# A chunked gated-attention layer on eight cores: a running total kept in a row of the gates, and a new order of the beginning

## What was changed

Slots of zeros now stand first, and each slot has a mark (`real`, 0 or 1) by which its gates are multiplied where they are split. From the third pair on (`CARRIED`) the total is not completed by matmuls in the bank: VectorE takes it out of row 0 of the bank and of the gates (`total`), ScalarE and VectorE split it into row 0 of `gate_hi` and `gate_lo`, and the triangle `carried`, whose row 0 is all ones, adds it to all rows. The first pair's key products start with the weights' high part. There are 28 warming products in place of 12. The first six outer products go to the banks of the gates, and the keys of the second pair to the banks of the outer products. Three additions of squares move from GpSimd to VectorE, and the order of loads, splits and products in the first pairs is another. The load of a mask and of ring unit 3 wait for what their memory is now used for.

```diff
-WARMING = 12
+WARMING = 28
...
+        CARRIED = 2
+
+        def rows_carried(p, i):
+
+            return 2 * (p - CARRIED) + i + 1
...
+        def bank_of_key(p, i):
+
+            return BANKS_G[i] if p == 1 else BANKS_K[i]
+
+        IN_Z = 6
+
+        def bank_of_outer(n):
+
+            return (BANKS_Z if n < IN_Z else BANKS_G)[n % 2]
...
             load_keys(4)
+            load_keys(6)
             sp.dma_start(b_gate[:, :], gate_bias).then_inc(bias_loaded, 16)
-            load_keys(6)
+            load_xT(1)
             sp.dma_start(const_in[:, :], const_small).then_inc(const_loaded, 16)
-            load_xT(1)
             load_x(1)
             load_x(0)
+            load_x(2)
             for p in range(PAIRS):
                 if p + 2 <= PAIRS:
                     load_xT(p + 2)
-                    load_x(p + 2)
+                if p + 3 <= PAIRS:
+                    load_x(p + 3)
+            for u in range(3):
+                load_unit(u)
+            sp.wait_ge(a_done, PAIRS + 1)
             sp.dma_start(future[:, :, :], future_mask).then_inc(future_loaded, 16)
-            for u in range(4):
-                load_unit(u)
+            sp.wait_ge(row_lo_done, rows_carried(PAIRS - 1, 1))
+            load_unit(3)
...
             def first_keys(k):
 
+                pe.wait_ge(wk_hi_done, k + 1)
+                for i in range(NT):
+                    for l in (xT_hi[0], xT_lo[0]):
+                        pe.matmul(ps[:, BANKS_K[i], :], l[:, k, tok(i)], wk_hi[:, k, :],
+                                  start=k == 0 and l is xT_hi[0], stop=False)
                 pe.wait_ge(wk_lo_done, k + 1)
                 for i in range(NT):
-                    ins = key_rows(0, i, k)
+                    ins = pe.matmul(ps[:, BANKS_K[i], :], xT_hi[0][:, k, tok(i)], wk_lo[:, k, :], start=False,
+                                    stop=k == KD - 1)
                     if k == KD - 1:
                         ins.then_inc(k_done, 1)
 
             def keys(p, i, first=0, end=KD):
 
-                pe.wait_ge(key_done, 2 * (p - 1) + i + 1)
+                if p == 2:
+                    pe.wait_ge(key_done, i + 1)
+                elif p > 2:
...
+                if p < CARRIED:
+                    add_gates(i, after, p == 0 and i == 0, r_done)
+                else:
+
+                    pe.wait_ge(row_lo_done, rows_carried(p, i))
+                    pe.wait_ge(decayed, 2 * p + i)
+                    add_gates(i, carried, True, r_done)
...
+                if n < 2:
+                    pe.wait_ge(z_ready, NT + n + 1)
+                elif IN_Z <= n < IN_Z + 2:
+                    pe.wait_ge(key_done, NT + n - IN_Z + 1)
...
             low_rank(0)
             for k in range(KD):
                 first_keys(k)
-                if k == 1:
+                if k == 2:
                     gates(0)
-                if k == 2:
+                if k == 3:
                     first_sums()
-            low_rank_high(1)
+            low_rank(1)
+            keys(1, 0, 0, 4)
+            gates(1)
             decays(0, 0)
-            low_rank_low(1)
-            keys(1, 0, 0, 2)
-            gates(1)
-            keys(1, 0, 2, 4)
+            keys(1, 0, 4)
             decays_passed(0, 0)
             decays(0, 1)
-            keys(1, 0, 4)
-            keys(1, 1, 0, 2)
+            keys(1, 1, 0, 4)
             decays_passed(0, 1)
-            keys(1, 1, 2)
-
-            for p in range(1, PAIRS):
-                if p == 1:
+            keys(1, 1, 4)
+
+            for c in range(3):
+                outer(0, c)
+            decays(1, 0)
+            low_rank(2)
+            decays_passed(1, 0)
+            decays(1, 1)
+            for c in range(3, 6):
+                outer(0, c)
+            outer(0, 6)
+            gates(2)
+            outer(0, 7)
+            for p in range(2, PAIRS):
+                keys(p, 0)
+                if p == 2:
+                    low_rank(p + 1)
+                    decays(p, 0)
+                else:
                     decays(p, 0)
                     low_rank(p + 1)
-                else:
-                    keys(p, 0, 0, 4)
-                    decays(p, 0)
-                    keys(p, 0, 4)
-                decays_passed(p, 0)
+                keys(p, 1, 0, 4)
                 decays(p, 1)
-                if p > 1:
-                    low_rank(p + 1)
-                    keys(p, 1)
-                    if p < PAIRS - 1:
-                        decays_passed(p, 1)
-                if p > 1:
-                    gates(p + 1)
+                keys(p, 1, 4)
+                gates(p + 1)
                 for c in range(KD):
                     outer(p - 1, c)
...
                 act.wait_ge(gate_done, gates_parts(p, i))
-                if p == PAIRS:
-                    act.wait_ge(r_done, 2 * PAIRS)
+                if p >= CARRIED:
+                    act.wait_ge(r_done, 2 * p)
                 elif p > 0:
                     act.wait_ge(r_summed, 2 * p)
-                hi(gate_hi[:, part, :], gate[:, part, :]).then_inc(gate_hi_done, 1)
+                act.activation(gate_hi[:, part, :], gate[:, part, :], ACT.Copy, scale=real[:, p:p + 1])\
+                    .then_inc(gate_hi_done, 1)
+
+            def row_hi(p, i):
+                act.wait_ge(gate_lo_done, gates_parts(p))
+                act.wait_ge(total_done, rows_carried(p, i))
+                hi(gate_hi[0:1, i, :], total_row[:, :]).then_inc(row_hi_done, 1)
...
-            for n in range(2):
-                pool.wait_ge(xT_squared, n + 1)
-                add_squares(4 * n, 4 * n + 2)
-            pool.wait_ge(squares_added, 2)
-            add_squares(0, 4)
             pool.wait_ge(const_loaded, 16)
-            pool.tensor_copy(tri[:, :, :], const[:, 0:3, :]).then_inc(tri_ready, 1)
+            pool.tensor_copy(tri[:, :, :], const[:, 0:4, :]).then_inc(tri_ready, 1)
...
-                lo(gate_lo[:, part, :], gate[:, part, :], gate_hi[:, part, :]).then_inc(gate_lo_done, 1)
+                dve.scalar_tensor_tensor(out=gate_lo[:, part, :], in0=gate[:, part, :], scalar=real[:, p:p + 1],
+                                         in1=gate_hi[:, part, :].bitcast(F32), op0=ALU.mult, op1=ALU.subtract)\
+                    .then_inc(gate_lo_done, 1)
+
+            def total(p, i):
+
+                to = (p, 1) if i == 0 else (p + 1, 0)
+                n = rows_carried(*to)
+                dve.wait_ge(decayed, 2 * p + i + 1)
+                if n > 1:
+                    dve.wait_ge(row_lo_done, n - 1)
+                dve.scalar_tensor_tensor(out=total_row[:, :], in0=gate[0:1, i, :], scalar=real[0:1, p:p + 1],
+                                         in1=ps[0:1, BANK_R, :], op0=ALU.mult, op1=ALU.add).then_inc(total_done, 1)
+
+            def row_lo(p, i):
+                dve.wait_ge(row_hi_done, rows_carried(p, i))
+                lo(gate_lo[0:1, i, :], total_row[:, :], gate_hi[0:1, i, :]).then_inc(row_lo_done, 1)
...
             weights_of_a()
             for part in range(4):
                 turned_lo(0, part)
             first_weights_lo(0, 2)
             rank_lo(0)
+            first_weights_lo(2, 3)
 
             mid = slice(2 * RANK, 4 * RANK)
             dve.wait_ge(wa2_loaded, 16)
             step(dve.tensor_copy(wa2_parts[:, :], wa2_raw[:, :]))
             dve.tensor_tensor(wa2_parts[mid, :], wa2_raw[mid, :], wa2_parts[mid, :].bitcast(F32), ALU.subtract)\
                 .then_inc(wa2_ready, 1)
-            first_weights_lo(2, 6)
+            first_weights_lo(3, 4)
+            for n in range(2):
+                dve.wait_ge(xT_squared, n + 1)
+                add_squares(4 * n, 4 * n + 2)
+            dve.wait_ge(squares_added, 2)
+            add_squares(0, 4)
+            first_weights_lo(4, 6)
             variances(0)
...
+            rows_lo(1, 1)
+            add_outer(0, 6)
+            gates_in(2, 0)
+            gates_in(2, 1)
+            add_outer(0, 7)
+            turned_lo(3, 0)
+            gates_min(2)
+            turned_lo(3, 1)
+            turned_lo(3, 2)
+            gates_of(2)
+            turned_lo(3, 3)
+            gates_lo(2)
...
+            row_lo(2, 0)
+            for p in range(2, PAIRS):
+                total(p, 0)
                 decayed_keys(p, 0)
+                row_lo(p, 1)
                 rank_lo(p + 1)
-
-                if p == 1:
-                    decayed_keys(p, 1)
+                decayed_keys(p, 1)
+                if p < PAIRS - 1:
+                    total(p, 1)
                 variances(p + 1)
-                if p == 1:
-                    add_outer(0, 0)
                 roots(p + 1)
-                if p > 1:
-                    decayed_keys(p, 1)
                 gates_in(p + 1, 0)
-                if p == 1:
-                    add_outer(0, 1)
                 gates_in(p + 1, 1)
                 for c in range(KD):
-                    if p > 1 or c >= 2:
-                        add_outer(p - 1, c)
-
```

(140 more changed lines are left out.)

19 lines of the change are left out of this document (9 added, 10 removed).

## What the kernel has to compute

```python
def gla_mixer(h, w_in, w_a2, b_a, norm_g, w_out):        # SEQ 2048, D 1024, CHUNK 64, 4 heads
    q, k, v, r, a_low = jnp.split(h @ w_in, ...)
    log_a = jax.nn.log_sigmoid((a_low @ w_a2 + b_a).astype(f32)) / GLA_TAU
    lc = jnp.cumsum(chunks(log_a, GLA_DK), axis=2)
    ...
    d_state = jnp.einsum('bcshd,bcshv->bchdv', k * jnp.exp(lend - lc), v)
    _, s_prev = lax.scan(step, s0, ...)                  # s = exp(lend) * s + d_state
    o = o + jnp.einsum('bclhd,bchdv->bclhv', q_fwd, s_prev)
    ...

def reference(x, ...):
    h = x + gla_mixer(rmsnorm(x, norm_mix_g[0]), ...)
    h = h + swiglu_ffn(rmsnorm(h, norm_ffn_g[0]), ffn_w_gu[0], ffn_w_down[0])
    return rmsnorm(h, final_norm_g)
```

## The kernel as it stood

| | |
|---|---|
| median of 3 runs | 520.61 us (520.56 to 521.26) |
| the profiled execution's own time | 520.81 us |
| span of its slowest core (core 2) | 518.9 us (others from 515.4) |
| granted clock of that core, mean | 0.987 |
| TensorE matmul (PE) busy | 504.2 us (97%), 2380 matmuls |
| VectorE (DVE) busy | 326.0 us (63%) |
| ScalarE (ACT) busy | 278.0 us (54%) |
| GpSimd (POOL) busy | 27.1 us (5%) |

### Profiler output for the unedited kernel

How to read it: one execution, slowest core, us unless ns; L and a number is a source line. 1 busy time by engine, 2 the same in 40 slices (tenths; PEclk the granted TensorE clock), 3 DMA queues, 4 the chain that set the end, 5 groups by cost and what they waited for, 6 DMA issues and landing times.

```text
span 518.9 us, 6347 instructions; the slowest of 8 cores (515.4 to 518.9 us)
## 1 busy us (share of the span) xinstructions
PE 504.2 (97%) x2380; PEld 419.7 (81%) x2380; DVE 326.0 (63%) x543; ACT 278.0 (54%) x460; POOL 27.1 (5%) x27
## 2 busy tenths in 40 slices
PE   6899999999999999999999999999999999999994
PEld 4678788888888888888888888888888888888884
DVE  3769858485757577774355576767755666654644
ACT  3568845454545453433445664855645655554642
POOL 1301101010101010000000000000000000000001
PEclk8799999999999999999999999999999999999998
DMA  7932304040407002054354267566666666666652
GB/s 192 345 125 76 135 0 163 0 163 1 163 1 247 7 1 81 2 165 119 104 140 121 82 183 213 170 198 172 188 182 193 184 181 189 186 184 197 190 154 82
DMA packets 32926, 71.08 MB, mean 137 GB/s; under 512 B 3488, under 2 KB 3744, under 8 KB 32000
## 3 DMA queue, kind: packets, MB, share of 16 engines
q1 hardware_dynamic: 32752, 70.41, 45.2%
q10 hardware_dynamic: 144, 0.26, 0.1%
HBM read 69.61 MB, written 1.05 MB: 136 GB/s over the span
## 4 chain that ended last, share of the span: by engine, by line
PE 94%; DVE 2%; DMA 2%; ACT 1%; issue 0%; SPq 0%; DVEq 0%; ACTq 0%
PE ps L537 16%; PE ps L538 16%; PE ps L541 16%; PE ps L368 12%; PE ps L369 12%; PE ps L370 12%; DMA wk_raw<-w_qk 2%; PE ps L381 1%; PE ps L440 1%; PE ps L439 1%; PE ps L388 1%; PE ps L671 1%; PE ps L558 1%; PE ps L621 1%; PE ps L622 1%; PE ps L403 1%
## 5 line engine op out<-in xcount | busy, mean ns | idle before, releaser
L1197 DVE SCALAR_TENSOR_TENSOR ring_lo<-ring_raw,first_in,ring_hi 128x512 fp32r<-128x512 f32 x144 | 101.0, 748 | 25.1 <-ACT ring_hi L809 24.3
L809 ACT ACTIVATE ring_hi<-ring_raw,first_in 128x512 fp32r<-128x512 f32 x144 | 96.1, 718 | 32.9 <-DMA ring_raw<-w_vr 9.1
L537 PE MATMUL ps<-ring_hi,hT_hi 128*128 128x512 f32 x176 | 69.6, 396 | 0.0
L538 PE MATMUL ps<-ring_hi,hT_lo 128*128 128x512 f32 x176 | 68.6, 390 | 0.0
L541 PE MATMUL ps<-ring_lo,hT_hi 128*128 128x512 f32 x176 | 54.3, 390 | 0.0
L368 PE MATMUL ps<-wk_hi,xT_hi 128*128 128x512 f32 x128 | 51.6, 404 | 1.2 <-DVE key L1176 0.6
L369 PE MATMUL ps<-wk_lo,xT_hi 128*128 128x512 f32 x128 | 51.0, 398 | 0.0
L370 PE MATMUL ps<-wk_hi,xT_lo 128*128 128x512 f32 x128 | 50.9, 398 | 0.0
L368 PE MATMUL ps<-key_hi,x_hi 128*128 128x512 f32 x112 | 44.3, 395 | 0.1
L369 PE MATMUL ps<-key_lo,x_hi 128*128 128x512 f32 x112 | 43.7, 390 | 0.0
L370 PE MATMUL ps<-key_hi,x_lo 128*128 128x512 f32 x112 | 43.7, 390 | 0.0
(11 more groups left out here) (196 smaller groups left out, 916.4 us busy)
## 6 DMA issues: line engine op xcount, KB each, us to landing
ring_raw<-w_gu SPq DMA_DIRECT2D x88, 256.0 KB, 3.4
ring_raw<-w_down SPq DMA_DIRECT2D x44, 256.0 KB, 3.0
x_stage<-x SPq DMA_DIRECT2D x8, 1024.0 KB, 8.4
ring_raw<-w_vr SPq DMA_DIRECT2D x32, 256.0 KB, 2.7
xT_raw<-xT SPq DMA_DIRECT2D x7, 1024.0 KB, 5.9
ring_raw<-w_out SPq DMA_DIRECT2D x16, 256.0 KB, 2.8
wk_raw<-w_qk SPq DMA_DIRECT2D x4, 512.0 KB, 9.8
ring_raw<-w_qk SPq DMA_DIRECT2D x8, 256.0 KB, 5.6
```

The costliest lines, as they stand in the source:

```text
L537: pe.matmul(ps[:, banks[t], :], l_hi[:, k, tok(t)], w_hi, start=first, stop=False)
L538: pe.matmul(ps[:, banks[t], :], l_lo[:, k, tok(t)], w_hi, start=False, stop=False)
L809: act.activation(ring_hi[slot][:, :], ring_raw[slot][:, :], ACT.Copy, scale=by)\
L1197: dve.scalar_tensor_tensor(out=ring_lo[slot][:, :], in0=ring_raw[slot][:, :], scalar=by, in1=ring_hi[slot][:, :].bitcast(F32), op0=ALU.mul ...
```

## On the chip

The edit cost 1.1% of the run time.

The changed kernel took 525.61 us (median of 4 runs, 525.37 to 528.5) against 520.59 us before: a ratio of 1.0108, 95% interval 1.0071 to 1.0144. It is slower by 5 us, where 8 us less were forecast.

A forecast was written before the change was run, and what follows sets the result against it. TensorE was taken to bound the kernel, with no idle time from 120 to 160 us. The terms summed as 520.6 - 4.2 (products) - 4.0 (start) = 512.4 us, between 509.2 and 516.4 us.

The forecast's parts named there:

- The products taken away: Running total of the gates: 10 times two triangle matmuls go, 20 x 0.208 = 4.2 us, all on the path.
- The row's chain: Between two tiles' decays: about 3 us on VectorE and ScalarE, covered by TensorE's key and low-rank products; nearly no wait.
- The start: First pair: TensorE's idle time and half speed go, its end moves from 32.2 us to near 28; counted as 4 us.
- the hole: TensorE's 2.2 us idle between 15 and 20 us, then half speed to 25 us; more warming products close it.
- 3 us of delay by warming: At the start: 28 warming products could last until 13 us and delay the first low-rank product by some 3 us.
- The strongest other way: Clock low through warming, 3 us late start, 1 us wait in each of ten row chains: 529 us; slower 0.06.

## Afterwards

### Why the prediction was wrong

**The main cause.** The change made VectorE's stream longer between the end of a pair's keys and the first addition of an outer product, and TensorE, which has two banks for outer products, waits there. The new order has the total row (0.73 us) and the variance and roots of the next pair (1.4 us with ScalarE's part) between the instruction that decays the second tile's keys and the additions, so the first addition starts 4.1 us behind that instruction. TensorE fills 2.7 us with two outer products and then idles 1.65 us in four pairs and 1.0 us in a fifth, 7.6 us in all. With these two pieces moved ahead of it, and nothing else altered, the kernel took 518.27 us, and the changed kernel on the same chip 525.76 us: 7.5 us. It is then 2.4 us faster than the kernel before (520.67 us) and not 5 us slower. With only the total moved, the sum of the waits fell to 4.9 us. So the greater part is not the row at all but the roots, which the new order put behind that instruction and which the kernel before had ahead of it.

**The products taken away.** I said that 20 matmuls go, that all of them lie on the path, and that this gives 4.2 us. They went. I priced one at 0.208 us by counting records in a window that also holds shorter products; on the timeline the next one starts 0.227 to 0.23 us later, so it is 4.5 us and not 4.2. The Trainium skill ("TensorE: Matmul & The Clock Gate", section "Back-to-back issue gap") has about 216 ns for a single one of 512 columns at full clock and about 131 ns for one in a sustained stream with weight loads; the 227 ns of this trace's stream are some 5% above the first and far from the second, and the measurement is what counts here. Part of the gain was real: with the total and the roots moved ahead, a pair takes 25.47 us where it took 26.15 us before, 0.68 us less, where four products fewer would be 0.91 us; some 0.2 us per pair is still lost at the first addition. From the gates of the fourth pair to the border product, where 14 products fewer would give 3.2 us, that kernel gained 1.6 us on the kernel before (114.0 and 115.6 us).

**The row's chain: the step that failed.** I said that some 3 us of exponential, total, high and low part between two tiles' decays would be covered by half a tile of keys and a low-rank product, and that I therefore expected nearly no wait. From the fourth pair on this chain was covered. In the third pair it was not: TensorE waits 2.6 us for the first row. On core 0 some 1.3 us of that are the two instructions that split the row (0.63 us on ScalarE, 0.68 us on VectorE), which come behind the low part of gates that are late themselves, and the clock is at 0.91 from 60 to 80 us. With the total completed by products again, that wait was 0.4 us. The larger miss is behind the chain: I did not follow VectorE's stream beyond it. VectorE also frees the outer products' banks, and the order of its stream, which the diff shows, puts total and roots behind an instruction that waits for TensorE's last key product. Before, the roots stood ahead of that instruction, in VectorE's idle time (it waited 2.67 us for TensorE behind them). I counted the new work by its duration and asked only who waits for its result, not who waits behind it.

**The start.** I said 4 us. The first pair's keys end 6.2 us earlier between the slowest cores of the two kernels and 3.1 us earlier on the median core, which had no drop of the clock. The forecast came from the slowest core alone, while the drop was on three of eight cores (ends of 31.1 to 32.2 us against 28.5 to 29.0 us). That more warming products close the hole was wrong as a reason: with 28 of them and nothing else changed, three cores still dropped to half or 0.7 of the clock at 20 to 25 us. With the new beginning but the total completed by products, the first pair ended at 26.3 us; so the rest of the new beginning is needed for it. Which part of it was not tried singly. The forecast 3 us of delay by warming did not come: the first nine warming products took 3.7 us (0.41 us each), but then 19 ran from 5 to 10 us (0.26 us each), and the first data product of the median core starts 0.4 us later than before.

**Where the start's gain went.** Of 3.1 us, and 1.4 us for six products fewer, nothing is left at the fourth pair's gates, which come 1.1 us later than before (76.6 and 75.5 us). The row, with the order that goes with it, costs most of it. With the same new beginning, but the total completed by products and VectorE's and ScalarE's order that of before, those gates come at 73.95 us, 2.7 us earlier, though six products more run ahead of them. The wait of 2.6 us is then 0.4 us, and the clock from 56 to 80 us is 0.99 to 1.00 on all cores, where in the changed kernel it is 0.93 on six of eight. On core 0 of the changed kernel the waits there are 0.4 us on the low part of the first decayed keys, 0.8 us on the first writes of GT and 2.6 us on the first row, and by my estimate 24 us at a clock of 0.93 cost 24 x 0.07 = 1.7 us: 5.5 us together, of 3.1 + 1.4 + 1.1 = 5.6 us to be explained. That sum is read from one trace, and its parts were not removed one by one.

**The strongest other way.** I named waits on the row in each of ten chains and a clock that stays low in the start, for 529 us. The side was right and the mechanism was not: the main wait was at the outer products, in five places, and only one of the ten chains cost TensorE a wait of over 0.2 us: the first, with 2.6 us.

### What to carry to other kernels

An engine that is 63% busy, as VectorE was here, can still hold the one that bounds the kernel: new work is priced by where it stands in its engine's stream. Look for the instruction ahead of it that waits for the bounding engine, and for the buffer that is freed behind it; the room is the number of buffers times the work on one (here two banks, 2.7 us), and what exceeded it was lost in every round (1.65 us in four pairs). Where only the roots stood in that place, 4.9 us were lost in all; where nothing did, the kernel took 7.5 us less. Put work whose inputs are there early ahead of the wait, not behind it. And where the time is that of the slowest core, read a stage on the median core too: here the median core's start gained 3.1 us, half of what the slowest cores show.

### What the runs showed of the hardware

The total is an instruction over one partition, and it takes as long as one over 128: 0.73 us for 1x512 against 0.75 us for the decayed keys' 128x512, in the changed kernel (count, ns shortest/median/longest):

```profile
L1242 DVE SCALAR_TENSOR_TENSOR total_row<-gate,first_in,ps x10: 725/730/735, 55.0 to 182.1; 1x512 f32<-1x512 f32 x10
L758 ACT ACTIVATE gate_hi<-total_row x10: 628/632/632, 70.8 to 182.9; 1x512 fp32r<-1x512 f32 x10
```

The Trainium skill ("VectorE: DVE Perf Modes", section "Why `tensor_reduce` can't reduce along partition axis") describes each partition's lane as a pipeline of its own that streams along the free dimension; the equal durations agree with that.

In the kernel before with 28 warming products in place of 12, TensorE was idle on two cores for about 2 us between 15 and 20 us, in the same place. In the 5 us after it the granted clock was 0.50 on the core with 1.9 us of idle time, and 1.00 on the one with 2.1 us; what decides between them stays open. At the low level the starts of two 512-column matmuls are 0.43 us apart, at the full one 0.227 us. The Trainium skill ("TensorE: Matmul & The Clock Gate", section "What's actually happening") names two states, 1.2 and 2.4 GHz, and the trace agrees with 0.43 us and 0.227 us.

The same kernel took 520.67 us on one chip and 552.75 us on another, at mean granted clocks of 0.99 and 0.92. On the second, 18 of 19 executions of the kernel before took from 548.7 to 555.1 us, so a gain of a few us in one stage was not to be read from the time, but it was from the timeline of the stretch at full clock.
